# TensorE's order in a backward step: the gate projection ahead of the output product

**Profile.** The page is one execution under the profiler, slowest core; times in us unless marked ns, Lnnn a source line. Parts: engine busy times, 40 slices in busy tenths (PEclk is TensorE's granted clock), DMA queues, the critical chain, the costliest instruction groups (busy, mean ns, idle before and its releaser), DMA issues.

```text
span 625.6 us, 11833 instructions; the slowest of 8 cores (619.5 to 625.6 us)
## 1 busy us (share of the span) xinstructions
PE 506.8 (81%) x3488; PEld 241.9 (39%) x3488; DVE 437.7 (70%) x821; ACT 400.0 (64%) x662; POOL 136.5 (22%) x124
## 2 busy tenths in 40 slices
PE   0879697999999787899999985577688998988890
PEld 0335254544544443344444442233333343334330
DVE  1224556788988855688788885467878888887574
ACT  2334156576777846678888786458868878874542
POOL 6000010000000110011211122020113356356476
PEclk9989989899999969999999998568889999998996
DMA  9999959323135590000000006500040321322324
GB/s 136 159 181 167 211 131 184 86 67 112 61 113 81 113 141 2 1 2 2 2 1 2 1 2 126 76 2 2 0 137 2 111 93 69 110 93 69 136 101 168
DMA packets 29805, 50.79 MB, mean 81 GB/s; under 512 B 1456, under 2 KB 23600, under 8 KB 29616
## 3 DMA queue, kind: packets, MB, share of 16 engines
q0 software_dynamic: 19808, 17.83, 21.2%
q1 hardware_dynamic: 9936, 32.22, 15.2%
HBM read 56.86 MB, written 8.39 MB: 104 GB/s over the span
## 4 chain that ended last, share of the span: by engine, by line
PE 38%; ACT 20%; issue 14%; DVE 12%; DMA 11%; POOL 4%; another core or an unknown queue 1%; DVEq 1%; ACTq 1%; POOLq 0%; SPq 0%
PE pr L229 14%; PE ps L229 12%; DMA xt<-xT 5%; DMA stg<-tab 4%; PE pv L458 3%; ACT x L613 2%; DVE y L893 2%; ACT x L611 2%; ACT sig L615 2%; ACT px L577 2%; ACT x L617 2%; ACT lnb L695 2%; PE pv L304 2%; POOL s L1151 1%; DVE ke L920 1%
## 5 line engine op out<-in xcount | busy, mean ns | idle before, releaser
L229 PE MATMUL ps<-xt,w 128*128 128x512 bf16 x576 | 151.0, 410 | 0.0
L229 PE MATMUL pr<-xt,w 128*128 128x512 bf16 x384 | 93.1, 389 | 5.1 <-DMA w<-w_in 4.9
L229 PEld LDWEIGHTS ps<-xt,w 128*128 128x128 bf16 x576 | 57.9, 105 | 65.7 <-issue 18.6
L611 ACT ACTIVATE x<-ps,der 128x512 f32<-128x512 f32 x40 | 27.6, 689 | 67.3 <-PE ps L229 53.0
L1151 POOL TENSOR_TENSOR s<-yr,cm 128x384 bf16<-128x384 f32 x32 | 26.5, 827 | 142.0 <-DVE yr L967 142.0
L229 PE MATMUL pr<-w,xs 128*128 128x512 bf16 x160 | 38.7, 407 | 21.8 <-DMA w<-w_in 17.3
L577 ACT ACTIVATE px<-ps 128x928 f32<-128x928 f32 (+1 forms) x48 | 46.1, 960 | 11.2 <-PE ps L279 11.1
L229 PEld LDWEIGHTS pr<-xt,w 128*128 128x128 bf16 x384 | 34.7, 99 | 47.5 <-issue 12.2
L1164 POOL TENSOR_TENSOR lnb<-lnb,lnp 128x1024 f32<-128x1024 f32 x15 | 35.3, 2355 | 68.4 <-ACT lnb L695 68.4
L229 PE MATMUL pr<-w,xt 128*128 128x512 bf16 x192 | 46.0, 384 | 0.4 <-DVE vh L881 0.4
L769 DVE TENSOR_TENSOR vx<-pr,bva 128x512 bf16<-128x512 f32 x20 | 13.8, 691 | 40.6 <-PE pr L229 40.6
(11 more groups left out here) (124 smaller groups left out, 1021.6 us busy)
## 6 DMA issues: line engine op xcount, KB each, us to landing
stg<-tab SPq DMA_DIRECT2D x12, 896.0 KB, 5.6
w<-w_in POOLq DMA_DIRECT2D x8, 1024.0 KB, 15.9
lnb<-xN SPq DMA_DIRECT2D x16, 512.0 KB, 3.6
out<-lnb SPq DMA_DIRECT2D x15, 512.0 KB, 2.7
xt<-xT POOLq DMA_DIRECT2D x4, 1024.0 KB, 29.2
xt<-xT POOLq DMA_DIRECT2D x4, 512.0 KB, 12.1
w<-w_out POOLq DMA_DIRECT2D x2, 1024.0 KB, 13.9
vx<-vx SPq DMA_DIRECT2D x16, 120.0 KB
```

Of the source, the lines that this page charges most:

```text
L229: ins = e.matmul(out, lhsT=lhs(k), rhs=rhs(k), start=(k == 0), stop=(k == 7))
L611: e.activation(out=x, in_=BZ, func=AF.Exp, scale=-1.0, bias=dc(D_NZ + 4 * d + h)).then_inc(S["ae"], 1)
```

**Timings so far.**

| | before |
|---|---|
| time, median of 3 runs | 625.52 us |
| profiled execution, slowest core: span | 625.6 us |
| cores: spans | 619.5 to 625.6 us |
| TensorE (PE) busy | 506.8 us, 81% |
| VectorE (DVE) busy | 437.7 us, 70% |
| ScalarE (ACT) busy | 400.0 us, 64% |
| GpSimd (POOL) busy | 136.5 us, 22% |
| 440 to 460 us: PE, DVE, ACT, POOL busy; granted clock | 14.98, 16.82, 16.61, 2.97 us of 20; 0.87 |
| 480 to 500 us: the same | 17.48, 17.51, 16.02, 11.05 us of 20; 1.00 |

**Reference program.**

```python
def step(S, inp):                       # one chunk of 64 tokens, one direction
    qc, kc, vc, gc = inp
    b = jnp.cumsum(gc, axis=2)
    b_last = b[:, :, -1:, :]
    o_inter = jnp.einsum('bhtd,bhde->bhte', qc * jnp.exp(b), S)
    ...
    o_intra = jnp.einsum('bhts,bhse->bhte', a, vc)
    S = jnp.exp(b_last[:, :, 0, :, None]) * S + jnp.einsum('bhsd,bhse->bhde', kc * jnp.exp(b_last - b), vc)
    return S, o_inter + o_intra
...
o_h = (o_fwd + o_bwd).transpose(0, 2, 1, 3)
o_h = o_h * lax.rsqrt(jnp.mean(jnp.square(o_h), axis=-1, keepdims=True) + RMS_EPS)
o_h = o_h.reshape(B, T, D_HG) * hg_norm_gain.astype(jnp.float32)
o_h = o_h.astype(x.dtype) * jax.nn.silu(g_h)
y = jnp.einsum('bte,ed->btd', jnp.concatenate([o_a, o_h], axis=-1), w_out) + b_out
r = (DEEPNORM_ALPHA * x + y).astype(jnp.float32)
# then LayerNorm of r, with ln_gain and ln_bias
```

**Change tried.**

`ghblk(o)` moves from behind `omat(o)` to ahead of it, in the steps of the backward direction that have both. No instruction is added, dropped or altered, and every wait stays where it belongs.

```diff
                 if n < 40:
                     tmat(n)
+                if bo:
+                    ghblk(o)
                 if o < 40 and unit(o)[3]:
                     omat(o)
-                if bo:
-                    ghblk(o)
                 if n < 40:
                     kvmat(n)
                 if bo:
```

**After the run.** The edit cost 2.0% of the run time.

With the change the kernel took 637.14 us (median of 4 runs, 634.3 to 639.31); before, on the same chip, 625.15 us. The ratio is 1.020, with a 95% interval of 1.0181 to 1.0218: slower by 12 us, clear of noise, and just at the 2% line: the interval has 2% in it. Some runs, of the kernel before too, have one die at a lower clock; ratios leave disturbed runs out, so they can differ from the quotient of two medians.

The account below looks back on a forecast made before the run. The prediction took VectorE's loop over the backward steps, with next to no slack behind TensorE's output product, as the bound. Early steps add 7 to 9 us, later ones nothing: 625.5 + 8 = about 633.5; predicted 633 us, 80% range 626 to 640.

Parts of the forecast that it names:

- The place and the mechanism: Early backward steps: 2.14 us TensorE idle is no room; the gate block's bank frees at 457.94, delaying the output product a whole block.
- The step that was mis-sized: Steps before the LayerNorm rows: VectorE's loop grows 1.7 to 2.0 us each, four to five times 1.8, some 7 to 9 us.
- up to 3 us where the clock falls: Same early steps: growth of VectorE's loop per step at a lower clock, against 1.7 to 2.0 us at full clock.
- The later steps: Ten or so later backward steps: output product about 0.8 us later, its sum about 0.4 us, nothing lost or gained.
- the filled 0.96 us of idle: Later backward steps: the gate bank is free early and the block fills TensorE's 0.96 us wait, with nothing gained.
- The way to the other side: Ten steps' filled 0.96 us idle shortens TensorE's round, ScalarE's waits absorb the early delay: about 619 us; no separate chance given.

**Why the prediction was right, and where it was too small.**

Some words for what follows. The gate block is the eight matmuls of the output gate's projection, which the change puts ahead of the output product on TensorE. The sum is VectorE's addition of the output product to the forward direction's output (line 975); there are sixteen, and a step is the time from one to the next. The loop runs from the start of the GpSimd instruction that makes the first decayed states s (line 1151) to the sixteenth sum. Times are those of the slowest core where no other is named.

**The place and the mechanism.** The prediction said that the 2 us of idle ahead of TensorE's output product only look like room for the gate block: the block reuses the bank that VectorE's previous gate product still reads, that product ends as late as GpSimd's s, and so the output product moves back by a whole block. This held, and it is the main cause of the 12 us. After the change the gate block waited 2.46 to 2.80 us for the gate product in four steps, VectorE's sum waited 2.06 to 3.64 us for the output product, and the four steps between the first and the fifth sum took 46.69 us instead of 37.66. The whole loop took 178.81 us instead of 167.56. With a second bank for the block in those steps, and the changed order kept, the kernel took 631.2 us (ratio 1.0024), the wait was gone, the same four steps took 35.76 us, and the loop lost 10.16 of the 11.25 us that the change had added. The second bank in the old order altered nothing that could be measured (ratio 0.9996). With only the first four blocks moved, the kernel took 637.3 us, ratio 1.0135, and the loop grew by 7.36 us; with only the other twelve, the loop grew by 3.87 us.

The block could hold back the output product because TensorE takes its matmuls in order: in the last of these steps the product stood 3.47 us (463.45 to 466.92) with its input from GpSimd ready, behind a block that first waited and then ran. The Trainium skill, PSUM — Partial Sum Buffer, section Engine vs sequencer instructions, says that matmuls start and complete in program order; the traces agree.

**The step that was mis-sized.** The prediction counted four to five blocks at 1.8 us, 7 to 9 us in all. It named up to 3 us where the clock falls, but put no such term into its sum, although the row that it read had the block at 3.48 us. It was five blocks and 10.75 us: 1.72 us at the first, then 2.30, 1.20, 2.44 and 3.09 for the steps that end with the second to the fifth sum. What was missing is the clock. The second to the fifth gate block in the kernel after:

```profile
429.14 3.54 PE L229 MATMUL ps<-xt,w 128*128 128x512 bf16 x8 [2.80 <-DVE ge L988]
...
441.37 1.89 PE L229 MATMUL ps<-xt,w 128*128 128x512 bf16 x8 [2.46 <-DVE ge L988]
...
452.00 2.63 PE L229 MATMUL ps<-xt,w 128*128 128x512 bf16 x8 [2.73 <-DVE ge L988]
...
463.80 3.29 PE L229 MATMUL ps<-xt,w 128*128 128x512 bf16 x8 [2.73 <-DVE ge L988]
```

Windows of the kernel after around these blocks: the stretch, its length, the busy times of PE, PEld, DVE, ACT and POOL with their counts, and then the granted clock, the DMA share and GB/s:

```profile
428.00:434.00 6.00, 4.21 (x20) 1.83 (x20) 2.36 (x5) 2.65 (x4) 1.37 (x2) 0.72 0.01 3
440.00:444.00 4.00, 2.56 (x20) 1.46 (x20) 1.77 (x5) 2.83 (x5) 1.41 (x2) 1.00 0.00 0
450.00:456.00 6.00, 3.91 (x20) 2.19 (x20) 2.51 (x6) 3.47 (x6) 1.41 (x2) 0.75 0.07 12
462.00:468.00 6.00, 3.96 (x20) 1.77 (x20) 2.27 (x6) 3.26 (x6) 1.41 (x2) 0.72 0.02 8
```

The clock is the third number from the end. In the second row it is 1.00, the block takes 1.89 us, and the step takes 10.64 us. In the others part of the stretch is at 1.2 GHz, half of full speed, the block takes 3.54, 2.63 and 3.29 us, and the steps take 12.23, 11.78 and 12.04 us. TensorE had idled 2.46 to 2.80 us before the block in all four.

How much of the 9.03 us that the four steps grew is the clock can be estimated. Four steps of 10.64 us would be 42.56 us, 4.9 more than before; the other 4.1 us are then the lower clock. The step of 10.64 us is 1.69 us longer than the shortest step before (8.95), which is the size that was predicted for full clock. But the four steps before were 9.42 us on average, so the net delay at full clock is 1.2 us a step and not 1.8. One size was too large and one was left out of the sum, and they cancelled in part; that 633 came so near is to that extent luck.

Other cores bear the estimate out. Core 4 of the same execution had three of these four steps at 10.64 to 10.71 us and one at 11.55, 43.54 us in all, where the seven other cores needed 46.69 to 46.72. In the kernel before all eight needed 37.36 to 37.66. So of some 9.3 us in these steps about 3.2 come and go with the clock. That is read from cores that differ in it; no run held the clock fixed.

The clock fell in this part before the change too (a block took 3.48 us at 458.52), but there the block stood behind the output product and VectorE went on meanwhile. The order put the slow block onto the path. The Trainium skill, TensorE: Matmul & The Clock Gate, section What's actually happening, says that the throttled clock is the default and that activity releases it. The low clock right behind an idle stretch agrees, though the block at full clock shows that such an idle does not always bring it.

**The later steps.** The prediction took nothing lost there: the output product comes about 0.8 us later, the sum about 0.4, but the square of the sum on ScalarE waits for ScalarE's ket (the copy of the transposed keys) anyway. This missed by a little. Timeline of the kernel after, such a step:

```profile
488.92 1.90 PE L229 MATMUL ps<-xt,w 128*128 128x512 bf16 x8
...
490.65 0.22 PE L398 MATMUL pr<-at,vh 128*128 128x128 bf16 x1
...
491.44 0.69 DVE L975 TENSOR_TENSOR o<-pr,of 128x512 f32<-128x512 f32 x1 [0.46 <-PE pr L400]
491.61 0.58 ACT L623 ACTIVATE ket<-pv 128x512 bf16<-128x512 f32 x1
...
492.28 0.63 ACT L658 ACTIVATE rs<-o 128x512 f32<-128x512 f32 x1
...
493.16 1.10 PE L448 MATMUL pv<-rs,onesf 128*128 128x512 f32 x2 [0.23 <-ACT rs L658]
```

The square starts 0.67 us after ket does; before the change it was 0.48 us (484.03 and 484.51). It now starts 0.15 us behind the end of the sum (492.13), just as it did in the early step where the profile names the sum as its releaser (468.39 and 468.54). So the later sum, and no longer ket alone, sets its start. The listing of before had warned of this, since there the square started 0.10 us ahead of ket's listed end at 484.61. Those 0.19 us pass to the mean-square product, the output projection behind it and the next forget gate, and a step takes 11.87 us instead of 11.67. From the sixth to the sixteenth sum it is 116.55 us instead of 115.18, 1.4 us.

In one step the change gained: from the fifth to the sixth sum it is 11.87 us instead of 12.74. Before the change the slow block stood behind the output product, and it had a price there in this one step: on the five cores where the fifth block ran at the lower clock the step took 12.74 to 12.88 us, on the three where it took 1.89 us the step took 11.70. That the filled 0.96 us of idle brought nothing, as the prediction said, held: TensorE then waited 1.28 us for ket.

**The way to the other side**, that the filled idle shortens the later steps and ScalarE's waits absorb the early delay, is not seen: the later steps grew, and in the four early steps ScalarE waited 1.60 to 3.19 us for the sum where it had waited at most 0.17. Its price had no full working either: ten times 0.96 us off 625.5 is 616 us, not 619. The predicted 633 us was 4 us short, inside its range; the direction was right.

**What to carry to other kernels.**

An engine's idle time is room for a piece of work only if that work is ready when the idle begins: look up what its wait, and the last reader of its buffer, will be at the new place. Here, in one of the early steps before the change, the moved block's bank came free at 457.94 and the idle ended at 457.98, so the block filled nothing and pushed back everything behind it in the queue. The Trainium skill, Perfetto Trace Analysis, section Optimization Strategy, says that a bubble which repeats can mean too little PSUM for the next tile. Here the repeated wait for the bank appears with the reordering and goes with the second bank, so order and buffers have to be changed together. And a block that runs just after an idle stretch should be priced at both clocks when it stands on the path, and the lower one belongs in the sum: here it took 2.63 to 3.54 us in three steps and 1.89 us in one.

**What was not expected of the hardware.**

The same eight matmuls after nearly the same idle of TensorE took either length in one execution: 1.89 us after 2.46 us of idle, 2.63 and 3.29 us after 2.73 us, and 3.54 us after 2.80 us. With two banks and the changed order, where the block fills the idle, all five early blocks of the slowest core took 1.90 us. The lower clock fell on other matmuls there: the two of a mean square took 2.05 us at 437.99, where they take 1.10 us otherwise.
